# A hybrid encoder step on one core: order of a reload, a slab's rounding and two waits in the passage from one layer to the next

### What does this kernel compute?

```python
def rmsnorm(x, g):
    xf = x.astype(jnp.float32)
    y = xf * lax.rsqrt(jnp.mean(xf * xf, axis=-1, keepdims=True) + RMS_EPS)
    return (y * g.astype(jnp.float32)).astype(x.dtype)

def residual_update(x, h_m, attn, w_out, g_post_mix, g_pre_ffn, w_ffn_in, w_ffn_out, g_post_ffn):
    x = x + rmsnorm(jnp.concatenate([h_m, attn], axis=-1) @ w_out, g_post_mix)
    h = rmsnorm(x, g_pre_ffn)
    gate, up = jnp.split(h @ w_ffn_in, 2, axis=-1)
    return x + rmsnorm((jax.nn.silu(gate) * up) @ w_ffn_out, g_post_ffn)

# for each layer l:
    h = rmsnorm(xp, g_pre_mix[l])
    qm, km, vm, om, ig, lf, qn, qr, ckv, kr = project_inputs(
        h, pos_p, w_in[l], b_gates[l], g_q_norm[l], w_uq[l], g_kv_norm[l])   # starts with h @ w_in
    ...
    xp = residual_update(xp, ...)
```

### What does the change do?

- The second, larger transfer that reads the residual back is issued by ScalarE behind its eight squares of the first group, instead of together with the first transfer, ahead of them (in both layers).
- The rounded part of the key slab (128x1024) is made by ScalarE, behind that issue, instead of by GpSimd. GpSimd waits for it and only subtracts.
- Ahead of the first group's `new_x` VectorE adds six sums of the second group instead of five, if another layer follows.
- The first six sums of a layer's end wait for their PSUM banks two at a time, ahead of the first, third and fifth sum, instead of for all banks ahead of the first.
- The slabs' release (`slab_free`) ahead of the next layer hangs on matmuls of the last sum of squares, and two drains of TensorE go.
- Several semaphores are joined with others to make room for the new one; what their waits stand for is the same. The wait for the stores moves from ScalarE's end to SyncE's.

```diff
@@ -315,7 +315,7 @@
         slab_free = [sem(f"slab_free{i}") for i in range(5)]
         tile_done = sem("tile_done")
         emptied = [sem("set_emptied0"), sem("set_emptied1")]
-        bank_emptied = sem("bank_emptied")
+        bank_emptied, key_hi = sem("bank_emptied"), sem("key_slab_hi_ready")
         x_spilled, x_back = sem("x_spilled"), sem("x_back")
         in_turned, taken_dve, taken_act = sem("in_turned_then_a_done"), sem("taken_dve_then_x_out"), sem("taken_act_then_a_out")
         row_rstd, diag_ready, row_spread, rows_rs = sem("row_rstd_then_g_hi"), sem("diag_ready_then_y_out"), sem("row_spread_then_x_done"), sem("rows_rs_then_gate_act")
...
@@ -539,10 +538,10 @@
                 else:
                     sp.wait_ge(rows_dve, C_ALL + (1 if c < CH - 1 else 2))
                 if c < CH - 1:
-                    sp.dma_start(o["y_prompt"][0, c * P:(c + 1) * P, :], ROWS[:, c * D:(c + 1) * D]).then_inc(out_stored, 16)
+                    sp.dma_start(o["y_prompt"][0, c * P:(c + 1) * P, :], ROWS[:, c * D:(c + 1) * D]).then_inc(m_stored, 16)
                 else:
-                    sp.dma_start(o["y_sample"][0, :, :], W2[0:DEC, 0:D]).then_inc(out_stored, 16)
-            sp.wait_ge(out_stored, 16 * CH)
+                    sp.dma_start(o["y_sample"][0, :, :], W2[0:DEC, 0:D]).then_inc(m_stored, 16)
+            sp.wait_ge(m_stored, 32 * LAYERS + 16 * CH)
 
 
         @block.gpsimd
@@ -585,11 +584,8 @@
 
             def key_split(l):
 
-                pool.wait_ge(raw_landed[1], (l * RAW_PLAIN + RAW_PAIRS[1] + 1) * 16)
-                pool.wait_ge(ff_ready, l * 5)
+                pool.wait_ge(key_hi, l)
                 raw = RAW[:, SLAB:2 * SLAB]
-                pool.tensor_tensor(KEYH[:, :], raw, ONES[:, 0:1].broadcast_to([P, SLAB]), ALU.mult)
-                pool.drain()
                 pool.tensor_tensor(KEYL[:, :], raw, KEYH[:, :], ALU.subtract).then_inc(slab_ready[1], 1)
                 pool.drain().then_inc(raw_free[1], 1)
 
@@ -1472,14 +1468,17 @@
                         return pe.matmul(out, wh, RL[:, x], start=False, stop=j == 1)
 
                     if n == 0 and m0 == 0:
-                        pe.wait_ge(a_out, A_OUT + 2 * (l + 1) * ROUNDS)
-                        pe.wait_ge(x_out, X_OUT + 3 * (l + 1) * ROUNDS)
-                        pe.wait_ge(y_out, Y_OUT + 2 * (l + 1) * ROUNDS)
-                        pe.wait_ge(c_out, 2 * (l + 1) * ROUNDS)
                         for j in range(2):
                             pe.wait_ge(unit_ready, l * MADE_ALL + 8 + MADE * BODIES + (2, 3)[j])
                             pe.wait_ge(ff_ready, l * 5 + 3 + j)
                             for m in range(6):
+                                if j == 0 and m == 0:
+                                    pe.wait_ge(a_out, A_OUT + 2 * (l + 1) * ROUNDS)
+                                if j == 0 and m == 2:
+                                    pe.wait_ge(x_out, X_OUT + 3 * (l + 1) * ROUNDS)
+                                if j == 0 and m == 4:
+                                    pe.wait_ge(y_out, Y_OUT + 2 * (l + 1) * ROUNDS)
+                                    pe.wait_ge(c_out, 2 * (l + 1) * ROUNDS)
                                 if j == 1 and m == 4:
                                     pe.wait_ge(unit_ready, (l + 1) * MADE_ALL)
                                 mm = half(m, j, (unit_used, slab_free[0])[m] if j == 0 and m < 2 else None)
@@ -1506,6 +1505,8 @@
                         for m in range(KT):
                             pe.wait_ge(sum_sq, l * 24 + n * KT + m + 1)
                             mm = pe.matmul(bank(6, TG), ONES[:, :], part(SQX, m, n), start=m == 0, stop=m == KT - 1)
+                            if n == NG - 1 and m < 2:
+                                mm.then_inc(slab_free[1 + m], 1)
                     mm.then_inc(post_ms, 1)
 
                 sum_group(0, 0, KT)
@@ -1518,8 +1519,6 @@
                 if l < LAYERS - 1:
                     new_x_squares(2 * l + 2, 0)
                 sum_group(2, 4, KT)
-                for slot in (1, 2):
-                    pe.drain().then_inc(slab_free[slot], 1)
                 sum_squares(2)
                 next_slabs = ((0, 0, 0), (1, 0, 5))
                 if l < LAYERS - 1:
@@ -2098,8 +2097,7 @@
                 body(BODIES - 1, True)
                 act.wait_ge(y_done, Y_DONE + 2 * (l + 1) * ROUNDS)
                 rows = lambda t, n: t.rearrange("p (k c) -> p k c", k=KT)[:, :, n * TG:(1 + 2 * n) * TG]
-                for n in range(2):
-                    act.dma_start(rows(X[:, :], n), rows(f_spill, n)).then_inc(f_back[n], 16)
+                act.dma_start(rows(X[:, :], 0), rows(f_spill, 0)).then_inc(f_back[0], 16)
                 act.preload_act_table_set("natural_log_exp_and_others")
 
                 def sum_square(n, m):
@@ -2110,6 +2108,11 @@
                 y, z = 2 * l + 1, 2 * l + 2
                 for m in range(KT):
                     sum_square(0, m)
+                act.dma_start(rows(X[:, :], 1), rows(f_spill, 1)).then_inc(f_back[1], 16)
+                if l < LAYERS - 1:
+                    act.wait_ge(raw_landed[1], ((l + 1) * RAW_PLAIN + RAW_PAIRS[1] + 1) * 16)
+                    act.wait_ge(ff_ready, (l + 1) * 5)
+                    act.activation(KEYH[:, :], RAW[:, SLAB:2 * SLAB], ACT.Copy).then_inc(key_hi, 1)
                 for m in range(3):
                     sum_square(1, m)
                 post_rstd(y, 0)
@@ -2163,7 +2166,6 @@
             for c in ACT_ROWS:
                 act.wait_ge(out_turned, C_ALL + c + 1)
                 act.activation(ROWS[:, c * D:(c + 1) * D], PS[:, OUT_BANKS[c] * BANK:(OUT_BANKS[c] + 2) * BANK], ACT.Copy).then_inc(rows_act, 1)
-            act.wait_ge(m_stored, 32 * LAYERS)
             act.wait_ge(state_stored, 16 + 128 * PAIRS * LAYERS)
             act.wait_ge(nat_stored, 64 * LAYERS)
 
@@ -2803,10 +2805,11 @@
                     if m >= 2:
                         add_sum_square(m - 1)
                 add_sum_square(KT - 1).then_inc(ss_added, 1)
-                for m in range(5):
+                early = 6 if l < LAYERS - 1 else 5
+                for m in range(early):
                     add_sum(1, m)
                 new_x(l, y, 0, 0)
-                for m in range(5, KT):
+                for m in range(early, KT):
                     add_sum(1, m)
                 add_sum(2, 0)
                 new_x(l, y, 0, 1)
...
```

More of the change, by code:

```diff
@@ L332, in encoder_step @@
         gate_exps, gate_turned, gates_ready = sem("gate_exps"), sem("gate_turned"), sem("gates_ready_then_mixer_cleared")
-        m_stored = sem("m_stored")
+        m_stored = sem("m_then_out_stored")
         state_loaded, state_stored, states_ready = sem("state_loaded"), sem("state_stored"), sem("states_ready")
@@ L341, in encoder_step @@
         lat_scaled, lat_hi, lat_ready = sem("lat_scaled"), sem("lat_hi"), sem("lat_ready")
-        cache_turned, cache_taken, new_taken = sem("cache_turned"), sem("cache_taken"), sem("new_taken")
-        kr_mul, kr_turned, kr_full = sem("kr_mul_then_v_ones"), sem("kr_then_wuk_turned"), sem("kr_full")
+        cache_turned, cache_taken = sem("cache_turned"), sem("cache_taken")
+        kr_mul, kr_turned, kr_new = sem("kr_mul_then_v_ones"), sem("kr_then_wuk_turned"), sem("kr_full_then_new_rows_taken")
         krope_hi, rows_known_hi, rows_set = sem("krope_hi"), sem("constant_rows_hi"), sem("rows_set")
@@ L357, in encoder_step @@
         ss_scores, ss_max, ss_exp, ss_probs = sem("sample_scores"), sem("sample_max"), sem("sample_exp"), sem("sample_probs")
-        ss_turned, pt_first, pt_second = sem("sample_turned"), sem("sample_pt_first"), sem("sample_pt_second")
-        ss_mixed, oc_hi, oc_lo, ss_wide, attn_out = sem("sample_mixed"), sem("sample_oc_hi"), sem("sample_oc_lo"), sem("sample_wide"), sem("attn_out")
+        ss_turned, pt_oc_hi = sem("sample_turned"), sem("sample_pt_first_second_then_oc_hi")
+        ss_mixed, ss_wide, oc_lo_out = sem("sample_mixed"), sem("sample_wide"), sem("sample_oc_lo_then_attn_out")
         mix_hi, mix_ready = sem("mix_hi"), sem("mix_ready")
@@ L362, in encoder_step @@
         out_turned, rows_act, rows_dve = sem("c_done_then_out_turned"), sem("rows_act"), sem("c_out_then_rows_dve")
-        out_stored = sem("out_stored")
         q_free, unit_sum, unit_ready, unit_used, g_part = sem("q_free"), sem("unit_sum"), sem("unit_ready"), sem("unit_used"), sem("g_part")
@@ L623, in _ @@
                 pool.wait_ge(lat_ready, l * 4 + 2)
-                pool.wait_ge(kr_full, l + 1)
+                pool.wait_ge(kr_new, 2 * l + 1)
                 wide = lambda t: t.rearrange("p (s h c) -> p s h c", s=2, h=HEADS)
@@ L675, in _ @@
                 pool.wait_ge(lat_ready, l * 4 + 4)
-                pool.wait_ge(new_taken, l + 1)
+                pool.wait_ge(kr_new, 2 * l + 2)
                 one32 = ONES[:, 0:1].unsqueeze(2).broadcast_to([P, 32, HD])
@@ L680, in _ @@
                 lo_parts(0)
```

(38 more changed lines are left out.)

### Where does the old version spend its time?

One profiled execution on the slowest core, in us unless ns is written; L12 is line 12 of the kernel. 1 busy time (PEld: TensorE's weight loads), 2 busy tenths in 40 slices (PEclk: granted clock), 3 DMA queues, 4 the chain that ended last, 5 costly groups with the idle time before them and its releaser, 6 DMA issues.

```text
span 2891.1 us, 45587 instructions
## 1 busy us (share of the span) xinstructions
PE 2829.2 (98%) x16937; PEld 2645.4 (92%) x16937; DVE 1615.3 (56%) x2157; ACT 984.3 (34%) x1930; POOL 1484.3 (51%) x1189
## 2 busy tenths in 40 slices
PE   8999999999999999999899999999999999999998
PEld 8999977789999999999799998776989999999997
DVE  7533345645765555655793334456467555655557
ACT  4222234532233333333342223354231333333334
POOL 2222233233378888887522222332424788888782
PEclk9999999999999999999999999899999999999999
DMA  5212210021212111211322212100212111111113
GB/s 170 50 38 37 32 39 1 1 97 44 97 30 59 44 58 44 58 44 44 110 90 55 32 31 39 32 1 1 104 60 75 45 53 49 47 54 44 47 55 135
DMA packets 208445, 154.77 MB, mean 54 GB/s; under 512 B 37736, under 2 KB 191992, under 8 KB 207552
## 3 DMA queue, kind: packets, MB, share of 16 engines
q1 hardware_dynamic: 191184, 111.16, 15.0%
q10 hardware_dynamic: 17136, 41.89, 3.8%
HBM read 128.43 MB, written 24.59 MB: 53 GB/s over the span
## 4 chain that ended last, share of the span: by engine, by line
PE 34%; issue 24%; POOLq 23%; POOL 13%; DVE 3%; ACT 2%; DVEq 1%; ACTq 0%; DMA 0%
PE acc L788 8%; PE acc L792 7%; PE acc L791 7%; POOL slab_lo L704 5%; POOLq L721 3%; POOLq L716 3%; POOLq L711 3%; POOL slab_raw L722 2%; POOLq L725 2%; POOLq L728 2%; POOLq L731 2%; POOLq L734 2%; POOL small_lo L704 2%; POOLq L667 1%; POOLq L670 1%
## 5 line engine op out<-in xcount | busy, mean ns | idle before, releaser
L704 POOL TENSOR_TENSOR slab_lo<-slab_raw,slab_hi 128x512 fp32r<-128x512 f32 (+1 forms) x376 | 414.2, 1110 | 98.8 <-ACT slab_hi L1977 63.2
L560 POOL TENSOR_TENSOR slab_hi<-slab_raw,ones 128x1024 fp32r<-128x1024 f32 x63 | 124.3, 1972 | 656.4 <-PE acc L788 458.7
L788 PE MATMUL acc<-act_hi,slab_hi 128*128 128x352 f32 x1296 | 427.9, 330 | 11.2 <-ACT residual L1694 8.7
L792 PE MATMUL acc<-act_lo,slab_hi 128*128 128x352 f32 x1296 | 417.3, 322 | 0.0
L791 PE MATMUL acc<-act_hi,slab_lo 128*128 128x352 f32 x1296 | 416.5, 321 | 0.0
L1977 ACT ACTIVATE slab_hi<-slab_raw 128x512 fp32r<-128x512 f32 (+1 forms) x372 | 193.4, 544 | 395.4 <-DMA slab_raw<-in_w_ffn_in 161.3
L1350 PE MATMUL acc<-act_hi,slab_hi 128*128 128x352 f32 x992 | 322.2, 325 | 0.9 <-ACT small_lo_f L2009 0.5
L1353 PE MATMUL acc<-act_hi,slab_lo 128*128 128x352 f32 x992 | 318.3, 321 | 0.0
L1354 PE MATMUL acc<-act_lo,slab_hi 128*128 128x352 f32 x992 | 318.0, 321 | 0.0
L2763 DVE TENSOR_TENSOR branch<-acc,branch 128x704 f32<-128x704 f32 x288 | 256.7, 891 | 88.4 <-PE acc L1418 74.0
L704 POOL TENSOR_TENSOR small_lo<-slab_raw,small_hi 128x256 fp32r<-128x256 f32 (+1 forms) x224 | 218.3, 978 | 113.8 <-ACT small_hi L1977 80.3
(11 more groups left out here) (514 smaller groups left out, 7301.4 us busy)
## 6 DMA issues: line engine op xcount, KB each, us to landing
slab_raw<-in_w_ffn_in SPq DMA_DIRECT2D x152, 256.0 KB, 3.0
slab_raw<-in_w_in SPq DMA_DIRECT2D x40, 512.0 KB, 4.7
slab_raw<-in_w_ffn_out SPq DMA_DIRECT2D x80, 256.0 KB, 2.6
x_spill<-residual ACTq DMA_DIRECT2D x2, 4224.0 KB, 11.5
residual<-x_spill ACTq DMA_DIRECT2D x2, 4224.0 KB, 12.7
f_spill<-residual ACTq DMA_DIRECT2D x2, 4224.0 KB, 12.4
slab_raw<-in_w_out SPq DMA_DIRECT2D x16, 512.0 KB, 4.3
slab_raw<-in_w_ffn_in SPq DMA_DIRECT2D x12, 512.0 KB, 3.8
```

Source lines behind the costliest of these rows:

```text
L560: pool.tensor_tensor(hi, raw, ONES[:, 0:1].broadcast_to([P, SLAB]), ALU.mult)
L704: pool.tensor_tensor(lo, QUAD[q][:, c0:c1], hi, ALU.subtract).then_inc(unit_ready, 1)
L788: mm = pe.matmul(out, wh, HH[:, x], start=k == 0, stop=False)
L792: mm = pe.matmul(out, wh, HL[:, x], start=False, stop=k == KT - 1)
```

### How long did it take before?

| what | value |
| --- | --- |
| time, median of 3 runs | 2886.68 us (2886.48 to 2892.9) |
| the profiled execution, its span | 2891.1 us |
| TensorE matmul busy | 2829.2 us, 98% |
| VectorE busy | 1615.3 us, 56% |
| GpSimd busy | 1484.3 us, 51% |
| ScalarE busy | 984.3 us, 34% |
| TensorE's waits from 1345 to 1510 us | 5.2 us for VectorE's addition of a sum (one wait), 1.3, 1.0, 0.4, 0.3 and 0.2 us for others |
| granted TensorE clock, 1408 to 1420 us | 1.00 |
| granted TensorE clock, 1420 to 1432 us | 0.95 |
| granted TensorE clock, 1432 to 1445 us | 0.78 |
| granted TensorE clock, 1445 to 1460 us | 1.00 |
| landing of the 1,408 KB part of the residual | 6.9 us from its issue |
| landing of the two slabs of 512 KB in that stretch | 13.9 us (median) from their issue |

### What was predicted before the run?

TensorE was taken to bound the whole span, but VectorE the passage between the layers. The terms 3.7 + 1.0 - 0.5 + 1.0 + 0.8 = 6.0 us led from 2886.7 to about 2880.7 us, range 2876.5 to 2885.5 us.

### What happened to the run time?

About level: a run takes 0.31% less time than it did.

The changed kernel takes 2880.68 us, median of 6 runs (2878.54 to 2884.19). Beside it the kernel before took 2888.09 us (2886.48 to 2892.9, 6 runs). The two medians differ by 7.4 us. The ratio estimated from these runs is 0.9969, with a 95% interval of 0.9958 to 0.9980: 9 us faster, between 5.8 and 12.1 us. The profiled execution has a span of 2880.7 us.

What follows compares the result with a forecast made beforehand.

Steps and rivals of the forecast that it cites:

- GpSimd's passes slow the scalings, and 3.7 us of that go: Between the layers: with the key slab landing earlier and ScalarE rounding it, the first group's four scalings take 3.7 us less.
- VectorE sets the end of the passage, so its gain is the gain: Between the layers, from 1442 us to the next projection: VectorE is hardly idle, so bringing it sooner moves everything behind.
- One sum ahead gives 1.0 us, by VectorE's wait for the root: Ahead of the second group's update: one more sum fills part of TensorE's 5.2 us idle; about 1.0 of 3.29 us goes.
- Waiting for PSUM banks two at a time gives 1.0 us in the passage and 0.8 us in the tail: Ahead of the first sum: TensorE's waits of 0.99 us (layer one) and 0.77 us (layer two) go, counted as 1.0 and 0.8.
- ScalarE's rounding and its later issue hold the first root by 0.5 us: Between the layers, on ScalarE: rounding the key slab and issuing the larger transfer may delay the first root by 0.5 us.
- The danger of a late landing: ScalarE stands at the key slab's landing, holding squares and roots; a 15 us stall gives about 2896 us; slower: chance 0.03.
- The forecast's other danger: The larger residual part lands after the second group's update wants it; a 15 us stall gives about 2896 us.
- winning back the whole wait of 3.29 us: Ahead of the second group's update: full recovery of VectorE's wait would just reach past the 0.3% bound; faster: chance 0.15.

### Why the forecast time held, and which of its terms did not

**The main cause.** In the passage from one layer to the next GpSimd split the key slab, in two passes of 2.3 and 2.4 us, exactly while VectorE scaled the first column group's branch; the four scalings took 5.79 us instead of 2.06. The addition of a sum that stands behind them on VectorE came late, and TensorE, which needs that sum's PSUM bank, had no work for 5.2 us; its granted clock fell, and its next products ran slow. The change gets both passes out of the way: the larger transfer goes later, so the slab lands earlier, ScalarE rounds it, and GpSimd's one remaining pass ends just ahead of the scalings. The test is the kernel before with the two passes cut to 8 columns (the next key product then reads the gate slab's parts, with as many matmuls): its passage took 77.4 instead of 83.4 us, 6.0 of the 7.0 us that the whole change won there. The passage runs from VectorE's work shortly ahead of the last sums to the next layer's gate bias. The last layer's tail, from the same point to the end, gave another 1.1 us, as it did in the kernel before with nothing changed but that the first sums wait for their PSUM banks two at a time. That is 8.1 us by the traces, beside a whole kernel 9 us faster (5.8 to 12.1 us).

These are TensorE's rows in the kernel before (timeline: start us, us, engine, line, operation, idle time before and what ended it), and VectorE's first operation on the next layer's product:

```profile
1432.56 0.66 PE L1468 MATMUL acc<-small_hi,slab_hi 128*128 128x352 f32 x1 [5.22 <-DVE branch L2791]
...
1434.48 6.45 PE L1508 MATMUL acc<-x_square,ones 128*128 128x352 f32 x16
...
1449.86 4.97 PE L1508 MATMUL acc<-x_square,ones 128*128 128x352 f32 x16 [0.37 <-issue]
...
1486.88 0.53 DVE L2286 COPY branch<-acc 64x352 f32<-64x352 f32 x1 [2.00 <-PE acc L758]
```

and these the rows of the changed kernel that answer to them:

```profile
1426.23 4.90 PE L1507 MATMUL acc<-x_square,ones 128*128 128x352 f32 x16
...
1444.12 2.63 PE L1507 MATMUL acc<-x_square,ones 128*128 128x352 f32 x8 [2.06 <-ACT x_square L2106]
...
1478.80 0.53 DVE L2288 COPY branch<-acc 64x352 f32<-64x352 f32 x1 [0.77 <-PE acc L754]
```

In the kernel before TensorE ended the passage: from 1432.56 us on it had one wait of 0.37 us, while VectorE, busy as it was, stood 2.00 us for it at the end. In the changed kernel TensorE waits 2.06 us for squares that VectorE feeds, and VectorE 0.77 us for TensorE at the end, so the two are closer to even. The sixteen matmul records of squares that took 6.45 us behind the long wait take 4.90 us at full clock.

Step by step:

- *GpSimd's passes slow the scalings, and 3.7 us of that go.* Right: 5.79 us became 2.07. The Trainium skill, "SBUF — State Buffer", section "Who interferes with whom", says that a VectorE instruction with two inputs in SBUF contends with a GpSimd instruction that reads SBUF (the on-chip buffer that all engines share), and that one with at most one SBUF input does not, outside the 2-port perf modes; the traces agree. With the rounding given back to GpSimd in the changed kernel, an addition of squares with both inputs in SBUF took 1.72 us beside a pass (0.53 without one), an addition with one input in PSUM 0.51 us inside one. The changed kernel keeps such a cost elsewhere: the gate slab's two passes hold an addition of squares each, 1.61 and 2.13 us instead of 0.53.
- *VectorE sets the end of the passage, so its gain is the gain.* Wrong from TensorE's long wait on, and the source of 1.2 of the 2.1 us that the sum lacks. By the second group's scalings VectorE was 5.8 us ahead (measured from the start of the passage); the end came 7.0 us sooner, because TensorE's product came last there and VectorE's wait for it fell from 2.00 to 0.77 us. TensorE's own account closes: the wait for the sum 5.2 us less, its slower clock 2.5 us less (from the end of that wait to the next products of squares 8.2 us, 5.7 at full clock), the wait for the banks 1.0 us and a drain 0.4 us less, against 2.1 and 0.3 us of waits that are new. That makes 6.7 of the 7.0 us. The other way round it shows again: with both parts of the residual issued together in the changed kernel VectorE was 4.3 us late at the second group's scalings, but the end 5.9 us, as TensorE's clock had fallen.
- *One sum ahead gives 1.0 us, by VectorE's wait for the root.* The wait fell by about that, from 3.29 to 2.20 us, but not by this sum alone: it is 2.20 us too with GpSimd's passes cut and five sums ahead, and in the changed kernel with five. In each of these TensorE's squares run at full clock. As a gain of the passage the term is mis-sized either way. Added alone to the kernel before, the sum ahead gave 2.8 us, since TensorE's clock then stayed up, though the scalings still took 5.7 us. Taken out of the changed kernel it cost 0.3 us, no more than one trace's swing. It and the removal of GpSimd's passes cure the same wait, so their gains cannot be added.
- *Waiting for PSUM banks two at a time gives 1.0 us in the passage and 0.8 us in the tail.* About right: the last layer's tail fell by 1.1 us, and in the passage TensorE's 0.99 us ahead of the first sum went. Alone in the kernel before, though, these waits shortened the passage by 1.9 us, about half of it by a clock that came back sooner.
- *ScalarE's rounding and its later issue hold the first root by 0.5 us.* The root was held by some 0.3 us, and it cost VectorE nothing: the sum ahead filled the time, and VectorE waited 0.59 us for the root, 0.71 before. ScalarE stood 0.38 us between the root's two halves, with no such gap before. The gap is there in the three kernels in which ScalarE rounds, also with the larger transfer issued early, and in none of the five others, so it goes with the rounding and not with the later issue. GpSimd's subtraction ran beside the root in just these three as well; which of the two makes the gap was not tried. The gain of having ScalarE round is much larger: with the rounding on GpSimd and the rest of the change kept, the passage was 78.7 us instead of 76.4.
- *The danger of a late landing.* It was real, but the change avoids it by its order: with both parts of the residual issued together and ScalarE rounding, ScalarE stood 4.7 us for the slab and the passage was 82.3 us. As made, the slab is there when ScalarE comes. The forecast's other danger, the larger part landing too late for the second group's update, did not show: VectorE's only wait ahead of that update was the 2.20 us for the root.

The sum was 6.0 us where the traces show 8.1: 1.2 us is TensorE's end of the passage, some 0.5 us the root that cost nothing, 0.3 us the tail. That the forecast time, 2880.7 us, met the measured 2880.68 is luck. The forecast started from 2886.7 us, the median of three runs, while the kernel before had a median of 2888.1 us over six; the start was 1.4 us low, and the sum 1.4 us short of the 7.4 us by which the medians differ. The forecast also said that winning back the whole wait of 3.29 us would just pass 0.3%; as 1.0 us of it was in the sum already, that gives 8.3 us, 0.29%, just under. The gain of 0.31% lies on that line, which the forecast called unlikely to be passed; the interval, 0.20% to 0.42%, leaves open on which side.

### What carries over to other kernels?

Where two engines take turns in a stretch, make the account for both: see which of them has hardly a wait behind the disputed point, and which waits for the other at the end, however busy each looks. A long wait of TensorE can cost more than its length, as the products behind it may run at a lower clock (2.5 us more behind the 5.2 us here), so independent work that is moved into the wait can pay twice, but two changes that fill the same wait pay once (2.8 us alone, 0.3 us beside the other, within one trace's swing). Put GpSimd's passes beside VectorE's reads of PSUM or ScalarE's work, not beside VectorE's operations with both inputs in SBUF, and see which transfer stands ahead of the data that such a pass waits for.

### What did the runs show of the hardware?

TensorE's granted clock stayed at 1.00 over single waits of 1.5 us (passes cut), 1.8 us (changed kernel with five sums ahead) and 2.1 us (changed kernel). It fell behind a wait of 2.6 us (both parts of the residual issued together: 0.60 over the next 4.2 us), and behind two waits of 1.0 and 1.55 us with six matmuls between them (GpSimd rounding in the changed kernel: 0.58 over 3.5 us), so the length of one wait does not tell it.

Behind the wait of 5.2 us in the kernel before, matmuls of 128x352 began 0.29 us apart instead of 0.16. With the two-at-a-time waits alone the wait was 5.1 us. Over a stretch of 17.6 us around it the mean granted clock was 0.81 in the kernel before and 0.90 with these waits: the two waits differed by 0.1 us, but the slow time behind them by about 1 us. The two levels are 1.2 and 2.4 GHz, as the Trainium skill's page "TensorE: Matmul & The Clock Gate" has it in "Part 1: The HAM clock gate (the "warmup" mystery)". The mean lies between them where a stretch holds matmuls at either spacing.

ScalarE's squares of 128x352 took 0.50 us beside a GpSimd pass over the gate slab and 0.50 us without one, in the changed kernel.

Stretches whose work no kernel here changed still differed between executions: the one between the passage's end and the last layer's tail took 1343.2 to 1349.4 us in the eight profiles. That swing is nearly as large as what the whole change moves, and it is why the passage was read from the traces.
